# Normalising neighbourhood probabilities before they are turned

### What is the reference?

```python
s = jnp.concatenate([s_loc.reshape(b, NA_HEADS, GRID_W, kh * kw), s_ctx], axis=-1)
p = jax.nn.softmax(s, axis=-1).astype(v_l.dtype)
p_loc = p[..., :kh * kw].reshape(b, NA_HEADS, GRID_W, kh, kw)
p_ctx = p[..., kh * kw:]
return jnp.einsum('bhqij,biqjhd->bqhd', p_loc, v_win) + jnp.einsum('bhqc,bchd->bqhd', p_ctx, v_c)
...
y_l = (o * jax.nn.silu(g_l)) @ w_out
```

### What was edited?

Each step's probabilities are multiplied by the reciprocal of their sum on VectorE, in place, after the next step's reduction and ahead of the low halves, and before TensorE turns them. The turn now waits for this instead of for the exponential. The two turns of the reciprocals, ScalarE's copy of them and GpSimd's product with the gate are gone; GpSimd multiplies the united product with the gate directly, and the buffer of the gate is free once that is done.

```diff
@@ tiles
-            inv, o = (c.sb(f"n_{x}", [P, 256]) for x in ("inv", "o"))
+            o = c.sb("n_o", [P, 256])
@@ SyncE, vg_in
                     if u >= 3:
-                        sp.wait_ge(gid, 2 * (u - 3) + 2)
+                        sp.wait_ge(od, 2 * (u - 3) + 2)
@@ TensorE, turn
                     if k == 0:
-                        pe.wait_ge(expd, p + 1)
+                        pe.wait_ge(nmd, p + 1)
@@ TensorE, product
                     if not second:
-                        pe.wait_ge(recd, 2 * gr + 2)
                         if gr >= 2:
                             pe.wait_ge(sumd, gr - 1)
-                            pe.wait_ge(invd, gr - 1)
-                        for r in range(2):
-                            at = (2 * gr + r) % 8
-                            pe.transpose(O[:, gr % 2, 256 + r * P:256 + (r + 1) * P],
-                                         rec[:, at:at + 1].broadcast_to([P, P]), consts["ident"][:, :])
@@ ScalarE, fold
-                    act.copy(inv[rows(a), :], O[rows(a), gr % 2, 256:512]).then_inc(invd, 1)
                     act.copy(half[rows(a), :], O[rows(1 - a), gr % 2, 0:256]).then_inc(halfd, 1)
@@ VectorE
-                def reciprocal(p):
+                def normalise(p):
                     dve.wait_ge(expd, p + 1)
                     dve.reciprocal(rec[:, p % 8:p % 8 + 1], sums[:, p % 8:p % 8 + 1]).then_inc(recd, 1)
+                    dve.wait_ge(recd, p + 1)
+                    dve.tensor_scalar(prob[:, p % 3, :], prob[:, p % 3, :], rec[:, p % 8:p % 8 + 1], None,
+                                      ALU.mult).then_inc(nmd, 1)
@@ VectorE, the loop over iterations p
                     if p < STEPS:
                         biggest(p)
+                    if 0 <= p - 1 < STEPS:
+                        normalise(p - 1)
                     if p > OUT and (p - OUT) % 2 == 1 and (p - OUT) // 2 < STEPS // 2:
                         unite((p - OUT) // 2)
                     if 0 <= q < STEPS:
                         low(q, 0)
                         low(q, 1)
-                    if 0 <= p - 1 < STEPS:
-                        reciprocal(p - 1)
@@ GpSimd
-                    pool.wait_ge(invd, gr + 1)
                     if a == 0:
                         pool.wait_ge(vl[slot], 96 * (gr // 4 + 1))
-                    if gr >= 2:
-                        pool.wait_ge(od, gr - 1)
-                    pool.tensor_tensor(inv[rows(a), :], inv[rows(a), :], g[rows(a), gr // 2 % 3, :], ALU.mult).then_inc(gid, 1)
-                    pool.wait_ge(gid, gr + 1)
                     pool.wait_ge(sumd, gr + 1)
                     if a == 0 and gr >= 2:
                         pool.wait_ge(old, gr // 2)
-                    pool.tensor_tensor(o[rows(a), :], half[rows(a), :], inv[rows(a), :], ALU.mult).then_inc(od, 1)
+                    pool.tensor_tensor(o[rows(a), :], half[rows(a), :], g[rows(a), gr // 2 % 3, :], ALU.mult).then_inc(od, 1)
```

More of the change, by code:

```diff
@@ L1769, in neighbourhood_and_out @@
         bl = [c.sem(f"bias_in{i}") for i in range(3)]
[L1770 to L1773, removed]
+        qkd, mxd, expd, recd, nmd, td, hid, lod = (c.sem(x_) for x_ in (
+            "n_scores", "n_max", "n_exp", "n_recip", "n_normed", "n_turned", "n_pt_hi", "n_pt_lo"))
+        pvd, halfd, sumd, od, ohd, old = (c.sem(x_) for x_ in (
+            "n_pv", "n_half", "n_summed", "n_gated", "n_o_hi", "n_o_lo"))
         om, xl, x2d, sqd, rtd, rcd, outd, st = (c.sem(x_) for x_ in (
```

### What did one profiled run look like?

One profiled execution on the slowest core, in us unless ns is written; L12 is line 12 of the kernel. 1 busy time (PEld: TensorE's weight loads), 2 busy tenths in 40 slices (PEclk: granted clock), 3 DMA queues, 4 the chain that ended last, 5 costly groups with the idle time before them and its releaser, 6 DMA issues. The chain is left out here.

```text
span 1636.0 us, 25862 instructions
## 1 busy us (share of the span) xinstructions
PE 1567.0 (96%) x9704; PEld 1352.1 (83%) x9704; DVE 797.8 (49%) x1880; ACT 784.9 (48%) x1804; POOL 308.5 (19%) x330
## 2 busy tenths in 40 slices
PE   6899999999999999989999999999998999999997
PEld 3677778897999999978877788889997888888886
DVE  4522212217888888844331211232214877766663
ACT  5321121217777777745541211222114887767772
POOL 1111201001222111101020000000910433333331
PEclk9999999999999999999999999999998999999999
DMA  9455502308111451043136566667657998888972
GB/s 362 141 172 175 180 26 84 116 33 258 24 23 24 140 170 50 17 129 98 57 101 187 176 180 180 194 189 228 187 152 243 312 316 248 263 253 242 267 207 65
DMA packets 202079, 264.52 MB, mean 162 GB/s; under 512 B 33394, under 2 KB 166084, under 8 KB 197828
## 3 DMA queue, kind: packets, MB, share of 16 engines
q1 hardware_dynamic: 199508, 254.49, 51.2%
q10 hardware_dynamic: 2448, 8.39, 2.0%
HBM read 193.62 MB, written 85.05 MB: 170 GB/s over the span
## 5 line engine op out<-in xcount | busy, mean ns | idle before, releaser
L1472 PE MATMUL p<-h_hi,w_hi 128*128 128x512 f32 (+1 forms) x448 | 168.2, 376 | 5.6 <-ACT g_stage L1587 2.5
L1473 PE MATMUL p<-h_lo,w_hi 128*128 128x512 f32 (+1 forms) x448 | 167.6, 374 | 0.0
L1474 PE MATMUL p<-h_hi,w_lo 128*128 128x512 f32 (+1 forms) x448 | 167.5, 374 | 0.0
L1065 ACT ACTIVATE prob<-S,nm,qk_inv 128x512 f32<-128x512 f32 (+1 forms) x208 | 146.3, 707 | 3.5 <-DVE nm L1001 3.5
L494 PE MATMUL pp<-h_hi,w_hi 128*128 128x512 f32 (+1 forms) x408 | 147.8, 362 | 0.0
L2032 DVE CUSTOM_DVE_ANT_0 nprob<-nS,bias_set 128x640 f32<-128x640 f32 x128 | 105.3, 823 | 81.5 <-PE nS L1878 57.7
L496 PE MATMUL pp<-h_hi,w_lo 128*128 128x512 f32 (+1 forms) x408 | 144.6, 354 | 0.0
L495 PE MATMUL pp<-h_lo,w_hi 128*128 128x512 f32 (+1 forms) x408 | 144.4, 354 | 0.0
L1959 ACT CAST npt_hi<-nTB 128x256 fp32r<-128x256 f32 (+1 forms) x256 | 102.4, 425 | 68.9 <-PE nTB L1889 66.5
L1077 ACT CAST pthi<-TB 128x512 fp32r<-128x512 f32 (+1 forms) x192 | 99.3, 517 | 63.0 <-PE TB L946 62.8
L1019 DVE TENSOR_TENSOR ptlo<-TB,pthi 128x512 fp32r<-128x512 f32 (+1 forms) x192 | 114.7, 597 | 29.7 <-ACT pthi L1077 27.9
(11 more groups left out here) (243 smaller groups left out, 4189.0 us busy)
## 6 DMA issues: line engine op xcount, KB each, us to landing
kq_scratch<-p_stage SPq DMA_DIRECT2D x128, 256.0 KB, 4.1
keys<-kq_scratch SPq DMA_DIRECT2D x32, 1024.0 KB, 5.4
bias_set<-bias_scratch SPq DMA_DIRECT2D x64, 384.0 KB, 6.9
wside<-in_mod_w SPq DMA_DIRECT2D x17, 1024.0 KB, 5.0
v_strip<-v_scratch SPq DMA_DIRECT2D x128, 128.0 KB, 5.8
bias_scratch<-bias_wide_scratch SPq DMA_DIRECT2D x16, 768.0 KB, 10.9
w_raw<-in_na_w_in SPq DMA_DIRECT2D x11, 1024.0 KB, 8.0
w_raw<-in_ga_w_in SPq DMA_DIRECT2D x9, 1024.0 KB, 5.4
```

The source lines that it names most:

```text
L1065: act.activation(prob[:, p % 5, a:a + n], S[:, score_bank(p, k), 0:n], ACT.Exp, bias=nm[:, p % 5:p % 5 + 1], scale=q_scale(h - 1, p) if p ...
L1472: pe.matmul(ps[:, bank, 0:width], whi[:, k, ws], hi[:, k, a:a + width], start=(k == 0), stop=False)
L1473: pe.matmul(ps[:, bank, 0:width], whi[:, k, ws], lo[:, k, a:a + width], start=False, stop=False)
L1474: last = pe.matmul(ps[:, bank, 0:width], wlo[:, k, ws], hi[:, k, a:a + width], start=False, stop=(k == KT - 1))
```

### How fast was the old version?

| | |
|---|---|
| median of 3 runs | 1636.37 us (1633.13 to 1645.58) |
| the profiled execution, its span | 1636.0 us |
| the 128 steps, first and last reduction over scores | 1246.0 to 1595.8 us |
| TensorE matmuls, share of the span | 96% |
| VectorE, ScalarE, GpSimd, share of the span | 49%, 48%, 19% |
| DMA, mean over the span | 162 GB/s |

### What was predicted before the run?

TensorE was taken to set the pace from the second strip on, with VectorE nearest its limit in the first. A 10 us gain less a 7 us loss gave 1633 us, range 1617 to 1652 in 8 cases of 10.

### Did it help?

Run time stayed within half a per cent, up by 0.48%.

The changed kernel takes 1645.01 us (median of 20 runs, 1642.70 to 1649.29) beside 1636.42 us of the kernel before (20 runs, 1630.11 to 1651.05): a ratio of 1.0048, 95% interval 1.0034 to 1.0062, or about 7.9 us (0.0048 x 1636; the medians themselves lie 8.6 us apart). It is slower by a small amount that is clear of the noise. The profiled execution has a span of 1641.2 us.

A forecast was written before the change was run, and what follows sets the result against it.

The forecast's parts named there:

- The first strip: First of four strips: VectorE's work grows from 1.93 to 2.4 us a step, so 36 steps lose 0.2 us each, 7 us.
- The pass's length: VectorE's added multiplication over 128x640: 0.49 us a step, the middle between 0.15 and 0.82; by the skill's table 0.4.
- The later strips: After the first strip: removing the reciprocals' turns frees TensorE 0.22 us per pair of steps, 10 us over 46 pairs.
- the 0.67 us of slack: After the first strip: VectorE's idle time per step ahead of its reduction, claimed enough to hold the added pass.
- The strongest rival: A 0.82 us pass costs the first strip 18 us and later strips their slack: about 1652 us; no separate chance given.

### Why was the prediction wrong?

The measured time, 1645.0 us, lies in the range of 1617 to 1652, but the forecast was a gain of 3 us (to 1633): 10 us gained in the later strips and 7 lost in the first. The measured outcome is a loss of 7.9 us.

**Main cause.** A step is one head with 128 queries, and the first of the four strips has no output projection beside the attention. VectorE's pass over 128x640, 0.576 us a step, makes VectorE the full engine of that strip: 39.14 of 40 us busy there, from 34.69. In the profiled executions the first 36 of the 128 steps take 87.55 instead of 79.67 us, and the gain that was to outweigh this in the later strips did not come: an undisturbed step there (no wait for loads, full clock) takes 2.743 us, from 2.717. With the pass left out of the changed kernel the 36 steps took 80.70 us and the kernel 1638.3 us, 1.0022 of the kernel before (1.0000 to 1.0043); with the pass added alone to the kernel before they took 88.76 us and the kernel 1653.3 us. With a 1 MB load for each pair of heads left out of the changed kernel they still took 88.01 us, so it is not a matter of loads.

**The first strip: right in its mechanism, and close in size partly by luck.** The prediction had 36 steps lose 0.2 us each, 7 us, since VectorE's 1.93 us of work a step would become 2.4. It became 2.40 us, from 1.91, and a step 2.45 us, from 2.16 (means over steps 16 to 32). So a steady step loses 0.29 us, not 0.2: the base of 2.22 us was read from two of the longer steps. But the first eight steps lose 0.25 us in all, and the 28 behind them 7.6.

**The pass's length: a little short.** Taken as 0.49 us, the middle between two rows; it took 0.554 us at the median and 0.576 in the mean. The Trainium skill, "VectorE: DVE Perf Modes", the perf-mode tier table, has two elements a cycle for this operation, and the estimate made of it was 0.4 us. The trace agrees that it is faster than the two-input pass of the same size (0.82 us), but not with 0.4: that estimate scaled the page's 1227 ns for 2048 elements down in proportion, and a pass does not shrink in proportion. In the kernel before, two-input passes over 1024 elements took 1.22 us and over 512 elements 0.69.

**The later strips: the step that failed.** The prediction counted the removed turns' 0.22 us per pair of steps as "10 us on the path that sets the end" after the first strip, and said that the pass "fits into the 0.67 us of slack". The turns were sized rightly: with the pass left out, an undisturbed step fell from 2.717 to 2.610 us, 0.107 a step or 0.21 a pair. The pass did not fit: it took this back and 0.026 us more. Late loads are not what took it in the changed kernel, whose product waited 2.6 us for values and gate, from 5.5 before.

First, slack. In six undisturbed steps of the kernel before VectorE idles 4.01 us ahead of its reductions, 0.67 a step. The shorter TensorE step takes 0.107 us of that, which leaves 0.56. The windows of these six steps, before and after, show what the pass adds to VectorE's busy time (the third figure behind the length), 0.53 us a step ((15.36 - 12.16) / 6):

```profile
1502.99:1519.29 16.30, 16.30 (x117) 14.98 (x115) 12.16 (x34) 12.86 (x31) 5.95 (x9) 1.00 0.92 277
```

```profile
1508.58:1525.04 16.46, 16.24 (x109) 14.33 (x108) 15.36 (x41) 12.31 (x28) 3.34 (x6) 1.00 0.89 267
```

By the sum it would just have fitted. But the step did not shrink, and VectorE still idles 0.18 us in it ((16.46 - 15.36) / 6). Slack is not all of use, since the engines wait for each other: TensorE's next turn needs VectorE's low halves, now behind the pass, and VectorE's next reduction needs TensorE's scores, behind turns, product and projection. The timeline of the changed kernel in a later strip shows both waits in one stretch:

```profile
1455.59 0.31 PEld L1889 LDWEIGHTS nTB<-ident,nprob 128*128 128x128 f32 x3 [0.20 <-DVE npt_lo L2041]
...
1456.38 0.66 DVE L2033 TENSOR_SCALAR nprob<-nprob,selector 128x640 f32<-128x640 f32 x1
...
1458.22 0.82 DVE L2025 CUSTOM_DVE_ANT_0 nprob<-nS,bias_set 128x640 f32<-128x640 f32 x1 [0.38 <-PE nS L1878]
...
1460.90 0.82 DVE L2025 CUSTOM_DVE_ANT_0 nprob<-nS,bias_set 128x640 f32<-128x640 f32 x1
```

TensorE waits 0.20 us for low halves, and behind that delay VectorE waits 0.38 us for scores. Two runs bear this out. With the pass in and the turns kept, the step was 2.822 us: the turns cost 0.079 us of TensorE's time beside the pass, so VectorE alone does not set the step, and the pass costs 0.133 us without them (2.743 - 2.610), so TensorE alone does not either.

Second, even without the pass not all of the gain reached the end. With the pass left out, the product waited 12.8 us for its values and gate, against 5.5 in the kernel before. The 128 steps were 4.8 us shorter in the profiled executions, but they began 3.9 us later, after more time at TensorE's lower clock in a stage that the change does not touch, and the kernel was no faster. With the 1 MB load per pair of heads left out of both, that wait grew by 0.8 us only, and the kernel without pass and turns was 0.34% faster than the one with the turns.

This is also why steps 36 to 127 of the changed kernel came out 2.0 us shorter in the profiled executions although its undisturbed step is longer. Being slower, it waited there 2.5 us less for values and gate. And in the kernel before TensorE's clock fell to 1.2 GHz for 3.4 us twice in these steps, at 1443.5 and 1477.7 us, behind waits of TensorE of 1.88 us for a gate and of 1.41 us ahead of turns; the three steps it touched took 2.7 us longer than their like, beyond the wait for the gate. In the changed kernel it did not fall there. The windows before and after (the figure behind the counts is the granted clock, as a share of 2.4 GHz):

```profile
1420.00:1460.00 40.00, 36.11 (x236) 32.14 (x235) 26.14 (x75) 28.75 (x68) 12.49 (x19) 0.96 0.86 240
1460.00:1500.00 40.00, 38.26 (x253) 34.04 (x251) 28.11 (x79) 30.25 (x73) 14.48 (x22) 0.96 0.87 252
```

```profile
1420.00:1460.00 40.00, 36.85 (x240) 31.58 (x239) 34.94 (x92) 28.91 (x66) 7.76 (x12) 1.00 0.85 242
1460.00:1500.00 40.00, 36.79 (x238) 31.42 (x237) 35.17 (x92) 28.48 (x66) 8.49 (x13) 1.00 0.88 263
```

**The strongest rival.** The prediction's case for a slower kernel, about 1652 us, had the right mechanism (first strip lost, slack of the later strips used up) but hung it on a pass of 0.82 us. At 0.576 us what was left of the slack was already of no use.

### What carries over to other kernels?

Two engines that wait for each other in every step do not give a step of the longer one's length: an engine's idle time is slack only for work that its partner does not wait for, and the same microsecond cannot be spent twice, once on added work and once on the partner's shorter step. Look at the stage with the least slack by itself: here the first strip and the four steps behind it, 36 of 128, lose 7.9 us, while an undisturbed step of the later strips changes by 0.026 us. Before a gain on the busiest engine is counted, look for the waits that would grow behind it, here those for loads, by leaving the rest of the change out. And set the granted clock of two profiled executions side by side before a few us between them are explained.

### What was not expected of the hardware?

VectorE's pass came in two lengths. Of 128 in the changed kernel, 103 took under 0.6 us and 25 took 0.65 us or more, up to 0.674, and these 25 are exactly those that ran beside GpSimd's subtraction for the low half of the gated output. The timeline has such a pair:

```profile
1298.78 0.74 POOL L2109 TENSOR_TENSOR on_lo<-n_o,on_hi 128x256 fp32r<-128x256 f32 x1
...
1299.20 0.67 DVE L2033 TENSOR_SCALAR nprob<-nprob,selector 128x640 f32<-128x640 f32 x1
```

The Trainium skill, "SBUF — State Buffer", section "Who interferes with whom", names a port pair that VectorE's two-port modes and GpSimd share, held for a whole instruction, while the other engine is blocked. The trace agrees that the two meet, but not that the later one stands still until the first is done: 0.32 us of GpSimd's 0.74 were left when the pass began, and it came out 0.12 us longer (0.674 - 0.554). With the pass moved behind the low halves it began before the subtraction, and then the subtraction grew, from 0.74 to 0.86 us: as far as GpSimd's spans tell, which are rough, the one that starts later pays.

The order on one engine was worth more than the amount: the same reciprocal and pass, moved from ahead of the low halves to behind them, made the kernel 17 us slower (1662.2 beside 1645.0 us, in separate series), as TensorE's turn then waited for the pass, 0.5 us a step in the first strip.

TensorE's clock fell where a wait of its ended, but not at each. From the fifth step on, the eight profiled executions of this case hold 54 waits of TensorE of 1.4 us or more. Within 2 us of the end of 14 of them the granted clock went from 2.4 to 1.2 GHz, for 3.4 us each time; no fall came elsewhere in the steps. What picks the 14, no run tells.
